# Reciprocals and sigmoids in an attention stage: from logarithm and exponential on ScalarE to a VectorE reciprocal and tanh

## The diff under test

The reciprocal of the sums is one VectorE instruction, ahead of the multiply of its unit, and bank 7 is freed by it. The gate's eviction moves to ScalarE as two reads of the dense bank: tanh(z/2) and z with its bias; VectorE then makes (tanh + 1) * z, and the factor 0.5 goes into the multiply with the heads' output. The gate's steps are added in two stages in place of three: the ScalarE part is added behind the units that `pump` adds after the dense group, the VectorE part after the next dense group. ScalarE loads `exp_and_others` instead of `natural_log_exp_and_others` for this stage.

```diff
-        waiting = [[], []]
-        def ga_step(key=None):
-            for k in waiting[1]:
-                self.add("silu3", k)
-            waiting[1] = waiting[0]
-            for k in waiting[0]:
-                self.add("silu2", k)
-            waiting[0] = []
-            if key is not None:
-                self.add("silu1", key)
-                waiting[0] = [key]
+        waiting = []
+        def ga_step():
+            while waiting:
+                self.add("silu2", waiting.pop())
...
-                ga_step(key)
+                ga_step()
                 pump()
+                self.add("silu1", key)
+                waiting.append(key)
...
# TensorE
-  freed[b] = [{"ga": (dve_silu, key + (1,)), "gr": ...
+  freed[b] = [{"ga": (act_silu, key + (1,)), "gr": ...
-  freed[7] = [(act_r, (ps, kh, n, 0))]
+  freed[7] = [(dve_head, (ps, kh, n, 0))]
...
# ScalarE
-  elif kind == "weighted":
-      w.wait_ge(pe_o, (ps, kh, n, 1))
-      ...
-      e.activation(out=lt, in_=BK[7], func=AF.Ln)...
-      e.activation(out=lt, in_=lt, func=AF.Exp, scale=-1.0)...
-  elif kind == "silu2":
-      w.wait_ge(dve_silu, key + (1,))
-      e.activation(out=gs[i], in_=gz[i], func=AF.Exp, scale=-1.0)...
-      e.activation(out=gs[i], in_=gs[i], func=AF.Ln, bias=one_t[:])...
-      e.activation(out=gs[i], in_=gs[i], func=AF.Exp, scale=-1.0)...
+  elif kind == "silu1":
+      table("exp_and_others")
+      w.wait_ge(pe_z, key)
+      ...
+      e.activation(out=gs[i], in_=BK[plan.bank[key]], func=AF.Tanh, scale=0.5, bias=hbin_c[:, t:t + 1])...
+      e.activation(out=gz[i], in_=BK[plan.bank[key]], func=AF.Identity, bias=bin_c[:, t:t + 1])...
...
# VectorE, "heads"
+  w.wait_ge(pe_o, key + (1,))
+  if n >= 2 or kh > 0:
+      w.wait_ge(dve_head, (ps, kh, n - 2, 1) if n >= 2 else (ps, kh - 1, n + 6, 1))
+  e.reciprocal(out=lt, in_=BK[7]).then_inc(dve_head.sem, dve_head.step(key + (0,)))
   w.wait_ge(pe_o, key + (0,))
-  w.wait_ge(act_r, key + (1,))
+  w.wait_ge(dve_head, key + (0,))
...
-  e.tensor_tensor(out=dst, in0=v4(ogt), in1=dst, op=ALU.mult)...
+  e.scalar_tensor_tensor(out=dst, in0=v4(ogt), scalar=0.5, in1=dst, op0=ALU.mult, op1=ALU.mult)...
# VectorE, the gate
-  elif kind == "silu1":
-      e.tensor_scalar(out=gz[i], in0=BK[plan.bank[key]], scalar1=bin_c[...], scalar2=-80.0, op0=ALU.add, op1=ALU.max)...
-  elif kind == "silu3":
-      e.tensor_tensor(out=gs[i], in0=gz[i], in1=gs[i], op=ALU.mult)...
-      e.tensor_tensor(out=dst, in0=gs[i], in1=dst, op=ALU.mult)...
+  elif kind == "silu2":
+      e.scalar_tensor_tensor(out=gs[i], in0=gs[i], scalar=1.0, in1=gz[i], op0=ALU.add, op1=ALU.mult)...
+      e.scalar_tensor_tensor(out=dst, in0=gs[i], scalar=0.5, in1=dst, op0=ALU.mult, op1=ALU.mult)...
```

More of the change, by code:

```diff
@@ L406, in one @@
         assert not items
-        ga_step()
         ga_step()
@@ L626, in emit @@
         act_p = signal("act_probabilities")
-        act_r = signal("act_reciprocal")
         act_silu = signal("act_silu")
@@ L734, in dense @@
                     else:
-                        freed[b] = [{"ga": (dve_silu, key + (1,)), "gr": (dve_gr, key + (2,))}.get(kind, (act_z, key))]
+                        freed[b] = [{"ga": (act_silu, key + (1,)), "gr": (dve_gr, key + (2,))}.get(kind, (act_z, key))]
                 elif kind == "y":
@@ L899, in scalar_program @@
                     e.activation(out=cl[:], in_=cl[:], func=AF.Ln, bias=one_t[:]).then_inc(act_const.sem, act_const.step("ln"))
+                    table("exp_and_others")
                 elif kind == "tables" and key == 1:
-                    table("natural_log_exp_and_others")
+                    table("exp_and_others")
                 elif kind == "move" and key[:2] == (1, "k"):
@@ L940, in scalar_program @@
                             act_p.sem, act_p.step(key + (which,)))
-                elif kind == "weighted":
-                    ps, kh, n = key
-                    lt = lts[n % 2]
-                    w.wait_ge(pe_o, (ps, kh, n, 1))
[L945 to L949, removed]
-                elif kind == "silu2":
-                    i = plan.nth["ga", key] % 2
-                    w.wait_ge(dve_silu, key + (1,))
[L953 to L957, removed]
+                elif kind == "silu1":
+                    i, t = plan.nth["ga", key] % 2, TGA + key[2]
+                    table("exp_and_others")
+                    w.wait_ge(pe_z, key)
+                    w.wait_ge(dve_carry, "halves")
+                    if plan.nth["ga", key] >= 2:
+                        w.wait_ge(dve_silu, plan.nth["ga", key] - 2)
+                    elif key[0] == 1:
+                        w.wait_ge(dve_o, (0, 7, 3))
+                    e.activation(out=gs[i], in_=BK[plan.bank[key]], func=AF.Tanh, scale=0.5, bias=hbin_c[:, t:t + 1]).then_inc(act_silu.sem, act_silu.step(key + (0,)))
+                    e.activation(out=gz[i], in_=BK[plan.bank[key]], func=AF.Identity, bias=bin_c[:, t:t + 1]).then_inc(act_silu.sem, act_silu.step(key + (1,)))
                 elif kind == "xr":
@@ L1219, in vector_program @@
                         w.wait_ge(dve_silu, (ps, "ga", 4 * kh + 3, n // 4, 3))
-                        e.tensor_tensor(out=dst, in0=v4(ogt), in1=dst, op=ALU.mult).then_inc(dve_head.sem, dve_head.step(key + (2,)))
-                elif kind == "silu1":
[L1222 to L1228, removed]
-                elif kind == "silu3":
+                        e.scalar_tensor_tensor(out=dst, in0=v4(ogt), scalar=0.5, in1=dst, op0=ALU.mult, op1=ALU.mult).then_inc(dve_head.sem, dve_head.step(key + (2,)))
+                elif kind == "silu2":
                     ps, _, j, c = key
@@ L1232, in vector_program @@
                     dst = OG[ps][:, j, 512 * c:512 * c + 512]
-                    w.wait_ge(act_silu, key + (2,))
+                    w.wait_ge(act_silu, key + (1,))
                     if j // 4 in (0, 3):
-                        e.tensor_tensor(out=gs[i], in0=gz[i], in1=gs[i], op=ALU.mult).then_inc(dve_silu.sem, dve_silu.step(key + (3,)))
+                        e.scalar_tensor_tensor(out=gs[i], in0=gs[i], scalar=1.0, in1=gz[i], op0=ALU.add, op1=ALU.mult).then_inc(dve_silu.sem, dve_silu.step(key + (3,)))
                         w.wait_ge(dve_silu, key + (3,))
                         w.wait_ge(dve_head, (ps, j // 4, 4 * c + 3, 1))
-                        e.tensor_tensor(out=dst, in0=gs[i], in1=dst, op=ALU.mult).then_inc(dve_silu.sem, dve_silu.step(key + (4,)))
+                        e.scalar_tensor_tensor(out=dst, in0=gs[i], scalar=0.5, in1=dst, op0=ALU.mult, op1=ALU.mult).then_inc(dve_silu.sem, dve_silu.step(key + (4,)))
                     else:
-                        e.tensor_tensor(out=dst, in0=gz[i], in1=gs[i], op=ALU.mult).then_inc(dve_silu.sem, dve_silu.step(key + (3,)))
+                        e.scalar_tensor_tensor(out=dst, in0=gs[i], scalar=1.0, in1=gz[i], op0=ALU.add, op1=ALU.mult).then_inc(dve_silu.sem, dve_silu.step(key + (3,)))
                     dve_silu.counts[plan.nth["ga", key]] = dve_silu.n
```

## What the kernel has to compute

```python
z = h @ w_in + b_in                    # split: rnn x, rnn gate, q, k, v, attention gate ga, merge gates
p = jnp.exp(s - m)                     # s: scores, window of 128, meta keys, one sink per head
denom = p.sum(-1, keepdims=True) + jnp.exp(sink - m)
o = einsum('bnkgqs,bnskd->bnqkgd', p / denom, vv)
y_b = (o * jax.nn.silu(ga)) @ w_attn_out
# beside it: y_a = (rg_lru(conv(x)) * silu(gr)) @ w_rnn_out
# merged = sigmoid(g_A) * y_a + sigmoid(g_B) * y_b ; out = merged @ w_o + b_o ; layer norm
```

## Where the time went without the edit

| | |
|---|---|
| time, median of 3 runs | 2323.52 us (2321.79 to 2427.57) |
| profiled execution: its time, span | 2321.85 us, 2320.3 us |
| TensorE matmuls busy | 2256.2 us (97%) |
| VectorE busy | 1328.1 us (57%) |
| ScalarE busy | 827.3 us (36%) |
| chain that ended last | PE 90%, DMA 4%, DVE 3%, ACT 1% |
| 47 table loads on ScalarE | 60.3 us |

### One profiled run, no edit

One profiled execution on the slowest core, in us unless ns is written; L12 is line 12 of the kernel. 1 busy time (PEld: TensorE's weight loads), 2 busy tenths in 40 slices (PEclk: granted clock), 3 DMA queues, 4 the chain that ended last, 5 costly groups with the idle time before them and its releaser, 6 DMA issues.

```text
span 2320.3 us, 32599 instructions; the slowest of 8 cores (2307.7 to 2320.3 us)
## 1 busy us (share of the span) xinstructions
PE 2256.2 (97%) x11680; PEld 1077.0 (46%) x11680; DVE 1328.1 (57%) x1741; ACT 827.3 (36%) x1178; POOL 170.5 (7%) x317
## 2 busy tenths in 40 slices
PE   4899999999999999999999999999999999999997
PEld 3544444555544444444454444444444444444443
DVE  7566776888744365112785677678885441111177
ACT  4446676566611123100012666665663000000100
POOL 1000000000000000110000000000000001100100
PEclk9999999999999999999999999999999999999999
DMA  8353343444389987767765344334446885644563
GB/s 229 61 98 71 74 77 60 73 82 73 64 205 232 210 172 144 124 113 145 230 188 118 65 82 80 66 64 80 80 71 153 212 207 100 118 83 77 92 223 127
DMA packets 92737, 279.64 MB, mean 121 GB/s; under 512 B 28564, under 2 KB 39572, under 8 KB 80148
## 3 DMA queue, kind: packets, MB, share of 16 engines
q0 software_dynamic: 44928, 160.45, 41.3%
q1 hardware_dynamic: 45828, 115.54, 15.1%
q10 hardware_dynamic: 1824, 1.58, 0.2%
HBM read 388.65 MB, written 37.75 MB: 184 GB/s over the span
## 4 chain that ended last, share of the span: by engine, by line
PE 90%; DMA 4%; DVE 3%; issue 1%; ACTq 1%; ACT 1%; SPq 0%; DVEq 0%; POOL 0%; POOLq 0%
PE ps L730 55%; PE ps L746 18%; PE ps L777 8%; PE ps L854 2%; DMA s_all<-w_o 2%; PE ps L835 2%; DMA s_all<-x 2%; PE ps L839 1%; ACTq L700 1%; PE ps L758 1%; PE ps L810 1%; DMA s_all<-s_all 1%; PE ps L817 1%; DVE s_all L1056 1%; SPq L1494 0%
## 5 line engine op out<-in xcount | busy, mean ns | idle before, releaser
L730 PE MATMUL ps<-s_all 128*128 128x512 bf16 (+2 forms) x6560 | 1386.2, 371 | 0.0
L730 PEld LDWEIGHTS ps<-s_all 128*128 128x128 bf16 x6560 | 637.2, 98 | 712.8 <-issue 17.7
L746 PE MATMUL ps<-s_all 128*128 128x512 bf16 x2048 | 447.9, 379 | 0.0
L1323 DVE SCALAR_TENSOR_TENSOR s_all<-s_all,ps 128x512 f32<-128x512 f32 x128 | 87.5, 686 | 530.3 <-PE ps L746 529.5
L1025 ACT ACTIVATE s_all<-ps,s_all 128x512 f32<-128x512 f32 x128 | 87.3, 687 | 665.4 <-PE ps L730 662.3
L746 PEld LDWEIGHTS ps<-s_all 128*128 128x128 bf16 x2048 | 200.3, 98 | 240.6
L777 PE MATMUL ps<-s_all 128*128 128x512 bf16 x1024 | 221.5, 379 | 2.6 <-DMA s_all<-w_o 2.6
L1415 POOL DMA_DIRECT2D s_all<-w_in x196 | 104.9, 536 | 1444.9 <-PE ps L730 1413.3
L939 ACT ACTIVATE s_all<-ps 128x1024 bf16<-128x1024 f32 x128 | 123.7, 1018 | 130.2 <-PE ps L810 130.1
L777 PEld LDWEIGHTS ps<-s_all 128*128 128x128 bf16 x1024 | 100.1, 98 | 123.6 <-issue 3.0
L1268 DVE SCALAR_TENSOR_TENSOR s_all<-s_all 128x1040 f32<-128x1040 f32 (+1 forms) x96 | 124.1, 1292 | 9.7
(11 more groups left out here) (112 smaller groups left out, 1717.0 us busy)
## 6 DMA issues: line engine op xcount, KB each, us to landing
s_all<-w_in POOLq DMA_DIRECT2D x196, 512.0 KB, 6.2
s_all<-x SPq DMA_DIRECT2D x32, 1024.0 KB, 8.5
s_all<-w_attn_out POOLq DMA_DIRECT2D x32, 512.0 KB, 6.7
s_all<-w_rnn_out POOLq DMA_DIRECT2D x32, 512.0 KB, 6.9
r_s<-s_all SPq DMA_DIRECT2D x16, 1024.0 KB, 6.1
s_all<-w_o POOLq DMA_DIRECT2D x32, 512.0 KB, 9.6
s_all<-r_s SPq DMA_DIRECT2D x16, 1024.0 KB, 6.6
out<-s_all SPq DMA_DIRECT2D x15, 1024.0 KB, 4.4
```

The costliest lines, as they stand in the source:

```text
L730: mm = e.matmul(bank[:, 0:n], lhsT=wt[:, kc, :], rhs=HT[ps][:, kc, cs:cs + n], start=kc == 0, stop=kc == 15)
L746: mm = e.matmul(bank, lhsT=wt[:, kc, :], rhs=src[:, kc, 512 * h:512 * h + 512], start=kc == 0, stop=kc == 15)
L1323: e.scalar_tensor_tensor(out=d, in0=d, scalar=1.0, in1=BK[plan.bank[key]], op0=ALU.add, op1=ALU.mult).then_inc(dve_y.sem, dve_y.step(key))
```

## Measured

Change in run time: +2.8%.

| | before | after |
|---|---|---|
| time, median | 2323.77 us (4 runs) | 2387.12 us (4 runs) |
| ratio, 95% interval | | 1.0275 [1.0251, 1.0298] |
| profiled execution: its time, span | 2321.85 us, 2320.3 us | 2385.36 us, 2383.8 us |
| TensorE busy | 2256.2 us (97%) | 2274.9 us (95%) |
| VectorE busy | 1328.1 us (57%) | 1486.4 us (62%) |

The kernel is 2.75% slower. Of the 63.5 us between the spans, 44.8 are more idle time of TensorE (span less busy: 64.1 us before, 108.9 after), and 18.7 are more busy time for the same 11680 matmuls. In some executions the cores of a die, or of both, ran at a lower clock and took longer: the medians include them, the ratios leave out the slowest, and the profiled executions, by which the experiments are compared, have none.

What follows compares the result with a forecast made beforehand. The prediction took TensorE to set the pace until VectorE's 32 reciprocals a pass (138 us) exceeded its room by 48 and 54 us: 2323 + 102 = 2425 us, range 2345 to 2500.

Steps and rivals of the forecast that it cites:

- its window in the prediction: Second attention stretch, taken as 1300 to 1500 us: TensorE busy 199.4 of 200 us, VectorE 140.2 us.
- 66 and 60 us of room: Attention stretches: TensorE sets the pace, leaving VectorE 66 us idle in the first and 60 us in the second.
- the work taken from ScalarE buys nothing: Attention stretches: ScalarE loses logarithm and exponential (0.60 and 0.63 us, 32 a pass) and gate work, all off the path.
- the sum: VectorE per pass: 32 reciprocals at 4.3 us, 138 us, against room of at most 90 and 84 us.
- The break-even: VectorE in the attention stretches: room of at most 90 and 84 us allows about 2.7 us per reciprocal.
- A reciprocal takes 4.3 us: VectorE reciprocal of 128x512: 4.3 us taken, between break-even and a 5.8 us bound; no row shows this size.
- a bound of 5.8 us: VectorE reciprocal of 128x512: 0.69 us streaming like the multiply plus 5.1 us for 512 elements.
- The 10 ns between a reciprocal and a copy of one element: VectorE: one element takes 164 against 154 ns; if paid per element, 512 of them add 5.1 us.
- 48 and 54 us: VectorE's reciprocal work beyond its room in the first and second pass, 102 us added in all.
- VectorE, in order, frees banks late and TensorE waits: Attention stretches: score banks and the two dense banks are freed late, so TensorE waits; 2323 + 102 us.
- The rival: VectorE reciprocal streams one element a cycle, 0.69 us, 22 us a pass; time stays 2320 us; within 2%: chance 0.22.

## Looking back

### Why the prediction was right, and which step was off

The main cause is shown. In each pass the attention stretch holds 32 units (one key head, 128 queries each), and each now has one VectorE reciprocal of 128x512. It takes 3.35 us, 64 of them are 214 us, and the stretches have not that much VectorE time to spare beside TensorE. With a copy (0.68 us) in the reciprocal's place and all else as changed the kernel took 2309.7 us, against 2387.1 with it and 2323.8 before.

The second stretch before, whole, from its first unit on (its window in the prediction began at 1300 us):

```profile
core 0: us, PE busy (x) PEld busy (x) DVE busy (x) ACT busy (x) POOL busy (x), PEclk, DMA share, GB/s
1262.00:1500.00 238.00, 232.52 (x1401) 104.31 (x1400) 163.42 (x245) 149.44 (x210) 14.31 (x27) 0.99 0.41 75
```

- *TensorE sets the pace and VectorE has 66 and 60 us of room in the two stretches; the work taken from ScalarE buys nothing.* The first half holds, but the 60 us are too few: the window from 1300 us has 29 of the 32 units that the sum charges. From 1262 us on VectorE is busy 163.4 us (DVE above) beside 232.5 of TensorE, 69 us of room. The second half holds in the stretches, but not at their ends: with the copy the kernel was 13 us faster than before, 7 of them because the first recurrent gate matmuls no longer wait 7.5 us for ScalarE. With the gate left as it was and only the reciprocal moved, that wait was still there, 13.0 us.
- *The break-even is about 2.7 us per reciprocal.* As a sum it stands: the kernel with the copy has 220 less 156.9 us left in the first pass, which over 32 units and with the copy's 0.68 us is 2.66 us. As a threshold it fails. With only 256 of the 512 columns inverted, at 1.75 us, the kernel was already 12 us above the copy, with 384 columns, at 2.55 us, 37. It was level with the kernel before at 1.75 us only because the rest of the change gave 13 us back.
- *A reciprocal takes 4.3 us, between the break-even and a bound of 5.8 us.* This is the term that was mis-sized: it took 3.352 us. The 10 ns between a reciprocal and a copy of one element, read as the price of each element, was too much: from 256 to 512 columns the time rose by 6.26 ns a column, and at 512 columns the reciprocal took 5.2 ns a column more than the copy. The 4.3 us were the middle of the two bounds, with no row behind them; that they lay within 1 us was luck. The Trainium skill, "VectorE: DVE Perf Modes" (First, the fixed hardware budget), says that the divide has a repeat count of 8; no run here shows the count itself.
- *32 of them, less the room, make 48 and 54 us, 2425 us in all.* With 3.352 us and the 69 us of room the same sum gives 17 and 14 us, 2354. From the first scores to the last, the stretches grew by 35 and 36 us, 72 in all; 7 came back at the recurrent gates. So errors of opposite sign met: the price was 61 us too high for 64 reciprocals and the room 9 us too small, while the sum left out some 40 us of the stretches' growth. That the total came within 38 us is in part luck.
- *VectorE, in order, frees banks late and TensorE waits.* Shown in this form: 44.8 us of waits for the reciprocal, 24 times, behind units only 5.1 us apart. It is the queue and not the one bank: with ScalarE taking the sums out of the bank early, the time stayed (2387.3 us in the profiled execution) and the waits moved to the multiply behind the reciprocal.

What the sum left out, as the traces suggest it: VectorE cannot use all its room, because most units come 5.1 or 8.5 us apart and the next unit's sums wait for the bank that this unit's reciprocal frees, so VectorE idles behind a long gap and is late behind a short one. Relief elsewhere helped alike: with the rotation of q (another VectorE step of the stretch) cut to a quarter of its columns for three of four key heads and the whole reciprocal kept the time fell to 2350.9 us, with 384 columns of the reciprocal to 2345.5. Then the pauses cost clock: with the copy the matmuls were busy 2252.3 us at a mean granted clock of 0.995, after the change 2274.9 at 0.986. Of the 76.7 us between the spans of these two, 22.6 are this longer busy time and 54.1 idle time. How much of either evenly spaced units, or a second bank for the sums, would save was not tried and stays open.

The rival, a reciprocal at the multiply's 0.69 us and no change in time, had the right condition, which the reciprocal did not meet: a copy of that length gave 2309.7 us.

### What to carry to other kernels

Before an operation moves to an engine that is not the bottleneck, add its length times its count to that engine's work in that stage, not in the whole run: VectorE was 57% busy overall and 70% in the stretch that mattered. Take the room from a window that holds the whole stage. Expect loss before the sum is full: here the stretch was 7 us longer where VectorE's work was 86% of it and 20 to 24 us at 96%. An instruction's price at one element did not give its price per element here; where that carries the whole sum, a pair of sizes is what is needed.

### What the runs showed of the hardware

The VectorE reciprocal of fp32 on 128 partitions took 1750, 2551 and 3352 ns for 256, 384 and 512 columns: 6.26 ns a column and 148 ns besides. That line gives 154 ns for one column, where the trace has 164 and a copy 154: at one element the price of a column is lost beside the fixed part. Out of SBUF it took as long as out of PSUM (3346 against 3352 ns). A copy of 512 columns took 683 ns. The two ScalarE instructions replaced (603 and 630 ns) were together less than half as long as the one VectorE instruction.
